# Experts of at most 64 rows: up products from packed rows, and halves folded and turned by one product

## The edit

For an expert of at most 64 rows there is now a path of its own (`few_expert`) on each of the three engines. The gathered rows of block 0 are also copied, high part and low part side by side (64 columns each), into the second half of `actT_hi`, and an up product uses these as one packed stationary operand: two products per 128 rows of weight where there were three. PSUM then holds the sums of the high part in partitions 0 to 63 and those of the low part in 64 to 127. ScalarE copies both banks whole to SBUF, and TensorE multiplies each 128 x 128 part of the copy with `both_halves` (two identities of 64, one above the other), in fp32, which adds the two halves and turns them in one product. Silu, gate, rounding and remainder then act on the turned form, 128 x 256 per panel. The former branch for few rows in the common path is removed.

```diff
+        both_halves = sb("both_halves", [P, HALF_P], scope=ffn)
...
-                        A(actT_hi[:, :, b * P:(b + 1) * P],
-                          ps[:, first_bank:first_bank + 2, :].rearrange("p c (k q) -> p (c k) q", q=P), ACT.Copy).then_inc(xg_hi_ready[b], 1)
+                        ins = A(actT_hi[:, :, b * P:(b + 1) * P],
+                          ps[:, first_bank:first_bank + 2, :].rearrange("p c (k q) -> p (c k) q", q=P), ACT.Copy)
+                        if b == 0:
+                            ins = A(actT_hi[:, :, P:P + HALF_P],
+                                    ps[:, first_bank:first_bank + 2, :].rearrange("p c (k q) -> p (c k) q", q=P)[:, :, 0:HALF_P], ACT.Copy)
+                        ins.then_inc(xg_hi_ready[b], 1)
...
+                        def few_expert():
+
+                            def round_at(i, loads, done):
+
+                                act.wait_ge(raw_loaded[i % RING], loads + (moe_loads[i % RING] + (i // RING + 1) * 16))
+                                act.wait_ge(split_used, done + i + 1)
+                                nc.scalar.copy(w_hi[:, i % SPLIT, :], w_raw[:, i % RING, :]).then_inc(split_hi, 1)
+
+                            def keep_both(to, held, last, done):
+
+                                act.wait_ge(split_used, done + (last + 1 + SPLIT))
+                                A(to[:, 0, :], bank(held), ACT.Copy).then_inc(fold_copied, 1)
+
+                            def silu_of(turned):
+                                act.wait_ge(gT_sent, turned)
+                                A(silu[:, 1, 0:2 * P], ps[:, FOLD_TURN, 0:2 * P], ACT.Silu).then_inc(silu_ready, 1)
+
+                            def gT_high(turned):
+                                act.wait_ge(gated_ready, turned)
+                                A(gT_hi[:, 0, :, 0:HALF_P], gated[:, 1, 0:2 * P].rearrange("p (c q) -> p c q", q=HALF_P),
+                                  ACT.Copy).then_inc(gT_hi_ready, 1)
+
+                            def places():
+                                act.wait_ge(place_sent, e + 1)
+                                A(place[:, 0, :], ps[:, 0, 0:SEQ], ACT.Copy).then_inc(place_copied, 1)
+                                act.wait_ge(place_copied, e + 1)
+                                A(place[HALF_P:P, 0, :], ps[0:HALF_P, 0, 0:SEQ], ACT.Copy).then_inc(place_ready, 1)
+
+                            loads0, done0 = act.snap(e * EXPERT.landed[0]), act.snap(e * EXPERT.n_split + moe_splits)
+                            panel_0 = act.snap(e * NP + moe_panels)
+                            act.sem_inc(xg_hi_ready[1], 1)
+                            round_at(3, loads0, done0)
+                            keep_both(silu, HW1, 1, done0)
+                            round_at(4, loads0, done0)
+                            places()
+                            round_at(5, loads0, done0)
+                            keep_both(gated, HW3, 3, done0)
+                            round_at(6, loads0, done0)
+
+                            def panel(loads, done, at, last):
+
+                                silu_of(at)
+                                round_at(7, loads, done)
+                                gT_high(at)
+                                keep_both(silu, HW1, 5, done)
+                                round_at(8, loads, done)
+                                round_at(9, loads, done)
+                                keep_both(gated, HW3, 7, done)
+                                if last:
+                                    return
+                                for i in (10, 11, 12):
+                                    round_at(i, loads, done)
+
+                            with act.Fori(1, NP - 1) as p:
+                                panel(act.snap(loads0 + (p - 1) * 16), act.snap(done0 + (p - 1) * PANEL_PIECES),
+                                      act.snap(panel_0 + p), False)
+                            loads6, done6 = act.snap(loads0 + (NP - 2) * 16), act.snap(done0 + (NP - 2) * PANEL_PIECES)
+                            panel(loads6, done6, panel_0 + (NP - 1), True)
+                            round_at(10, loads6, done6)
+                            round_at(11, loads6, done6)
+                            silu_of(panel_0 + NP)
+                            gT_high(panel_0 + NP)
+                            with act.If(e < EXPERTS - 1):
+                                round_at(12, loads6, done6)
+                                gathered_rows(0, e + 2, HW1)
+                                round_at(13, loads6, done6)
+                                round_at(14, loads6, done6)
+                            act.wait_ge(split_used, done0 + (EXPERT.n_split + SPLIT))
+                            A(hbuf[:, 0, 0:BANK], bank(0), ACT.Copy).then_inc(y_act, 1)
...
+                    TTn(both_halves[:, :], ident[:, 0:HALF_P], ident[:, HALF_P:P], ALU.add)
...
-                        nc.vector.tensor_copy(actT_lo[:, :, b * P:(b + 1) * P],
-                                              ps[:, first_bank:first_bank + 2, :].rearrange("p c (k q) -> p (c k) q", q=P)).then_inc(xg_lo_ready[b], 1)
+                        ins = nc.vector.tensor_copy(actT_lo[:, :, b * P:(b + 1) * P],
+                                                    ps[:, first_bank:first_bank + 2, :].rearrange("p c (k q) -> p (c k) q", q=P))
+                        if b == 0:
+                            ins = nc.vector.tensor_copy(actT_hi[:, :, P + HALF_P:2 * P],
+                                                        ps[:, first_bank:first_bank + 2, :].rearrange("p c (k q) -> p (c k) q", q=P)[:, :, 0:HALF_P])
+                        ins.then_inc(xg_lo_ready[b], 1)
...
+                        def few_expert():
+
+                            def rest_at(i, done):
+
+                                dve.wait_ge(split_hi, done + (i + 1 - RAW_PIECES))
+                                TTn(w_lo[:, i % SPLIT, :], w_raw[:, i % RING, :], w_hi[:, i % SPLIT, :].bitcast(F32),
+                                    ALU.subtract).then_inc(piece_used, 1)
+
+                            def gate_of(turned):
+                                dve.wait_ge(silu_ready, turned)
+                                TTn(gated[:, 1, 0:2 * P], silu[:, 1, 0:2 * P], ps[:, FOLD_TURN, 2 * P:4 * P], ALU.mult).then_inc(gated_ready, 1)
+
+                            def gT_low(turned):
+                                dve.wait_ge(gT_hi_ready, turned)
+                                TTn(gT_hi[:, 0, :, HALF_P:P], gated[:, 1, 0:2 * P].rearrange("p (c q) -> p c q", q=HALF_P),
+                                    gT_hi[:, 0, :, 0:HALF_P].bitcast(F32), ALU.subtract).then_inc(gT_lo_ready, 1)
+
+                            done0 = dve.snap(e * EXPERT.n_split + moe_splits)
+                            panel_0 = dve.snap(e * NP + moe_panels)
+                            dve.sem_inc(xg_lo_ready[1], 1)
+                            dve.sem_inc(fold_added, FOLDS)
+                            dve.sem_inc(packed_ready, 1)
+                            rest_at(3, done0)
+                            with dve.If(e > 0):
+                                add_rows(e)
+                            rest_at(4, done0)
+                            rest_at(5, done0)
+                            rest_at(6, done0)
+
+                            def panel(done, at, last):
+
+                                gate_of(at)
+                                rest_at(7, done)
+                                gT_low(at)
+                                rest_at(8, done)
+                                rest_at(9, done)
+                                if last:
+                                    return
+                                for i in (10, 11, 12):
+                                    rest_at(i, done)
+
+                            with dve.Fori(1, NP - 1) as p:
+                                panel(dve.snap(done0 + (p - 1) * PANEL_PIECES), dve.snap(panel_0 + p), False)
+                            pick_tokens(e + 1)
+                            done6 = dve.snap(done0 + (NP - 2) * PANEL_PIECES)
+                            panel(done6, panel_0 + (NP - 1), True)
+                            rest_at(10, done6)
+                            rest_at(11, done6)
+                            gate_of(panel_0 + NP)
+                            gT_low(panel_0 + NP)
+
+                            def keep_rows():
+                                dve.wait_ge(split_used, done0 + (EXPERT.n_split + SPLIT))
+                                nc.vector.tensor_copy(hbuf[:, 0, BANK:D], bank(1)).then_inc(y_dve, 1)
+
+                            with dve.If(e < EXPERTS - 1):
+                                rest_at(12, done6)
+                                gathered_rows(0, e + 2, 2)
+                                rest_at(13, done6)
+                                keep_rows()
+                                rest_at(14, done6)
+                            with dve.Else():
```

(101 more changed lines are left out.)

## The computation

```python
D_MODEL, SEQ, N_EXPERTS, TOP_K, D_FF_EXPERT = 1024, 256, 8, 2, 3584

def moe_swiglu(h, w_router, b_router, w1, w3, w2):
    xf = h.reshape(n_tok, d)
    logits = xf @ w_router + b_router
    top_logit, top_idx = lax.top_k(logits, TOP_K)
    top_w = jax.nn.softmax(top_logit, axis=-1)
    ...
    def expert_block(args):
        toks, e = args
        xb = xf[toks]
        return (jax.nn.silu(xb @ w1[e]) * (xb @ w3[e])) @ w2[e]
    ...
    y = y.at[row_tok].add(out * row_w[:, None])
```

## The kernel as it stood

| what | before |
|---|---|
| time, median of 3 runs (range) | 1779.9 us (1777.9 to 1781.67) |
| profiled execution, its span | 1779.2 us |
| TensorE products busy | 1695.2 us, 95% |
| TensorE weight loads busy | 1306.9 us, 73% |
| VectorE busy | 1375.4 us, 77% |
| ScalarE busy | 1026.8 us, 58% |
| bytes moved, mean rate | 502.24 MB, 282 GB/s |
| `w_hi` rounding, ScalarE (L755) | 333 x 1910 ns |
| `w_lo` remainder, VectorE (L1300) | 333 x 2290 ns |

### One profiled run, no edit

The page is one execution under the profiler, slowest core; times in us unless marked ns, Lnnn a source line. Parts: engine busy times, 40 slices in busy tenths (PEclk is TensorE's granted clock), DMA queues, the critical chain, the costliest instruction groups (busy, mean ns, idle before and its releaser), DMA issues.

```text
span 1779.2 us, 21351 instructions
## 1 busy us (share of the span) xinstructions
PE 1695.2 (95%) x7542; PEld 1306.9 (73%) x7543; DVE 1375.4 (77%) x1171; ACT 1026.8 (58%) x823; POOL 36.7 (2%) x40
## 2 busy tenths in 40 slices
PE   5999899999999898999999999999899999999995
PEld 2587758887677766777877778887677777787773
DVE  5686868676786886888888966656488889888887
ACT  1375433433465335777767765454477777777772
POOL 1100010000100000000000000000000000000000
PEclk9999999999999998999999999999999999999998
DMA  9885459774685246999999976666499999999992
GB/s 358 306 319 180 154 180 333 279 260 142 245 295 172 97 175 243 384 377 339 369 329 342 386 285 214 212 213 234 138 371 394 335 378 385 336 370 359 341 379 84
DMA packets 210530, 502.24 MB, mean 282 GB/s; under 512 B 9137, under 2 KB 13409, under 8 KB 210481
## 3 DMA queue, kind: packets, MB, share of 16 engines
q1 hardware_dynamic: 208770, 496.15, 77.5%
q0 software_dynamic: 1712, 5.43, 1.0%
HBM read 500.50 MB, written 1.05 MB: 282 GB/s over the span
## 4 chain that ended last, share of the span: by engine, by line
PE 84%; DVE 9%; issue 4%; DMA 2%; ACT 1%; DVEq 0%; SPq 0%; ACTq 0%
PE ps L1426 20%; PE ps L1428 19%; PE ps L1427 19%; PE ps L1432 5%; PE ps L1433 5%; PE ps L1437 4%; DVE w_lo L1300 3%; PE ps L1880 2%; PE ps L1953 2%; PE ps L1871 2%; PE ps L1925 2%; DMA w_raw<-in_w_mod_mix_dram 1%; DVE gates L1095 1%; DMA w_raw<-in_w_in_dram 1%; PE ps L1488 1%
## 5 line engine op out<-in xcount | busy, mean ns | idle before, releaser
L1300 DVE TENSOR_TENSOR w_lo<-w_raw,w_hi 128x2048 fp32r<-128x2048 f32 x333 | 757.9, 2290 | 197.3 <-ACT w_hi L755 195.4
L755 ACT CAST w_hi<-w_raw 128x2048 fp32r<-128x2048 f32 x333 | 635.9, 1910 | 199.7 <-PE ps L1433 107.3
L1426 PE MATMUL ps<-w_hi,actT_hi 128*128 128x512 f32 (+1 forms) x1464 | 584.2, 399 | 31.7 <-issue 11.2
L1428 PE MATMUL ps<-w_hi,actT_lo 128*128 128x512 f32 (+1 forms) x1464 | 567.3, 387 | 0.0
L1427 PE MATMUL ps<-w_lo,actT_hi 128*128 128x512 f32 (+1 forms) x1464 | 566.8, 387 | 0.0
L1426 PEld LDWEIGHTS ps<-w_hi,actT_hi 128*128 128x128 f32 x1464 | 277.0, 189 | 103.4 <-issue 26.6
L1428 PEld LDWEIGHTS ps<-w_hi,actT_lo 128*128 128x128 f32 x1464 | 276.9, 189 | 57.6
L1427 PEld LDWEIGHTS ps<-w_lo,actT_hi 128*128 128x128 f32 x1464 | 277.5, 190 | 55.2 <-issue 3.3
L878 DVE TENSOR_TENSOR w_lo<-w_raw,w_hi 128x2048 fp32r<-128x2048 f32 x81 | 185.4, 2290 | 91.3 <-ACT w_hi L498 91.0
L498 ACT CAST w_hi<-w_raw 128x2048 fp32r<-128x2048 f32 x81 | 154.5, 1909 | 112.0 <-PE ps L1428 98.8
L1432 PE MATMUL ps<-w_hi,gT_hi 128*128 128x512 f32 x448 | 183.3, 409 | 4.7 <-issue 1.9
(11 more groups left out here) (249 smaller groups left out, 1283.9 us busy)
## 6 DMA issues: line engine op xcount, KB each, us to landing
w_raw<-in_exp_w_dram SPq DMA_DIRECT2D x336, 1024.0 KB, 5.9
w_raw<-in_ffn_w_dram SPq DMA_DIRECT2D x33, 1024.0 KB, 5.3
w_raw<-in_w_mod_mix_dram SPq DMA_DIRECT2D x24, 1024.0 KB, 9.2
w_raw<-in_w_mod_ffn_dram SPq DMA_DIRECT2D x24, 1024.0 KB, 5.7
w_raw<-in_w_gate_dram SPq DMA_DIRECT2D x24, 1024.0 KB, 6.8
w_raw<-in_w_in_dram SPq DMA_DIRECT2D x14, 1024.0 KB, 6.4
w_raw<-in_w_out_dram SPq DMA_DIRECT2D x8, 1024.0 KB, 5.1
w_raw<-in_w_branch_c_dram SPq DMA_DIRECT2D x4, 1024.0 KB, 5.0
```

The costliest lines, as they stand in the source:

```text
L755: nc.scalar.copy(w_hi[:, i % SPLIT, :], w_raw[:, i % RING, :]).then_inc(split_hi, 1)
L1300: TTn(w_lo[:, i % SPLIT, :], w_raw[:, i % RING, :], w_hi[:, i % SPLIT, :].bitcast(F32), ALU.subtract).then_inc(piece_used, 1)
L1426: MM(to, hi, w_h, start=first, stop=False)
L1428: return MM(to, lo, w_h, start=False, stop=last)
```

## A guess before measuring

TensorE and VectorE, waiting on each other through three split buffers, set the 16.30 us panel; transfers come next. Savings of 21 us in panels and 7 us at expert boundaries gave 1752 us, range 1730 to 1772.

## Measured

Change in run time: -0.97%.

| what | after |
|---|---|
| time, median of 4 runs (range) | 1763.09 us (1757.26 to 1767.2) |
| ratio to the kernel before (95% interval) | 0.9903 (0.988 to 0.9925) |
| profiled execution: its time, its span | 1759.83 us, 1758.0 us |

The runs of after spread over 10 us, those of before over 4 us.

The account below looks back on a forecast made before the run.

Parts of the forecast that it names:

- TensorE stops being the limit and the next ones are close: Panels of experts with at most 64 rows: 3.5 us less TensorE work each; VectorE keeps 14.6 us, transfers need 15.6 to 15.9.
- 0.6 us more than the four turns: TensorE in each new panel: eight short fp32 products replace four turns, estimated to cost 0.6 us more.
- VectorE's work in a new panel at 14.6 us: VectorE per panel: only the gate gets shorter, 0.68 to about 0.42 us, so 14.6 us of work stays.
- the old panel's 64 products and turns on TensorE at 14.6 us: TensorE per old panel: 0.219 us per product, 686 in 150 us, so 64 products with turns take about 14.6 us.
- 0.6 us off each of 35 panels, 21 us: Panels of the five experts with at most 64 rows: each gets 0.6 us shorter, 35 panels, 21 us.
- the floor by transfers alone: Six loads per panel, 6.29 MB: at 395 to 404 GB/s a panel takes 15.6 to 15.9 us.
- 1.5 us off each expert at its ends, 7 us in all: Boundaries of the experts with at most 64 rows: 1.5 us saved per expert, 7 us in total.
- The doubled copies of gathered rows: Eight starts: the extra copies take about 1 us at each and were expected to be hidden.
- The strongest way to the other side: Three split buffers: bank copies and fold before refilling add 0.5 us per panel, about 1798 us; chance of slower 0.08.

## Looking back

### Why the prediction was right, and where its sum was not

**The main cause.** The kernel became faster because each panel of an expert with at most 64 rows has 48 products instead of 64. With the 16 products put back and all else as in the change, the kernel took 1820.7 us; without them 1763.1 us. The 57.6 us that this brings are mostly used up by the price of the new path itself: with the same number of products it is 41 us slower than the old one (1820.7 against 1780.0 us). What remains is about the measured 16.6 us. The time lies inside the predicted range, and the way was as forecast; the sum missed by 11 us, and three of its terms were mis-sized.

**TensorE stops being the limit and the next ones are close: right.** The old panels took 16.30 us each, in step with the loop through the three split buffers, and in 200 us of them ScalarE never waited for a transfer. The new ones begin at 14.88 us, so 1.42 of the 3.5 us taken from TensorE show. Two limits stand there, and each was shown on its own:

- *The chain through the fold.* The eight fp32 products that fold and turn take TensorE 1.70 us, ahead of the up piece that frees a split buffer; VectorE then waits 0.86 us in each panel. With half of them left out, and half of the transfers, a panel fell from 14.89 to 14.20 us and VectorE was busy for 14.04 of it. The prediction estimated 0.6 us more than the four turns; the turns held the next up product back by 0.36 us and the fold by 1.70, so it was 1.3 us.
- *The transfers.* 6.29 MB in 14.88 us would be 423 GB/s. The transfers gave 395 and 398 GB/s in the panels they held, and these took 15.59 and 16.18 us. The ring of six buffers is an advance that pays for the first short panels and is then used up. With half of every expert piece transferred all panels were short and the kernel took 1755.0 us, so 8 us went here. Halving the fold took 13.8 us off 25 panel steps (the five between the first six panels, in each of five experts) when transfers were halved, and 1.7 us when they were whole.

The Trainium skill's page "DMA: Bandwidth & Descriptors", section "Measured", gives 425 GB/s for one transfer of 16 MB and 341 GB/s for one of 1 MB, issued by GpSimd, on a core whose neighbour is idle. The traces here lie between the two: 1 MB pieces, issued by SyncE, several under way at once, at 385 to 398 GB/s.

Two readings were off without moving the sum. The prediction put VectorE's work in a new panel at 14.6 us by adding mean lengths; neighbouring records overlap a little, and by busy time it is 14.0 us. It put the old panel's 64 products and turns on TensorE at 14.6 us from a count of 686 products, of which 100 are short ones; at the 0.23 us from one product to the next that the timelines show, it is about 15 us.

**0.6 us off each of 35 panels, 21 us: the size and the number were off, in opposite ways.** By the traces the five steps between the first six panels of each such expert went from 407.4 to 380.8 us in total, 1.06 us for each of 25 steps. (The two traces differ by 21.2 us and the medians by 16.6, because the profiled execution of after was one of its two faster ones.) The average is more than the floor by transfers alone allowed, because the advance in the ring was left out of the sum. The number is less than 35, since the first and last panels of an expert do not run in the loop's rhythm: they lie in its ends.

**1.5 us off each expert at its ends, 7 us in all: wrong.** The rest of the span became 5.4 us longer (1371.8 to 1377.2 us), although TensorE does 32 products fewer at the ends of each such expert. The largest difference that the traces show there is one for which the prediction has no term. Ahead of the first product of the first and of the third of these experts TensorE stood still, with nothing to wait for that the profile shows ("issue"). Timeline of TensorE, before:

```profile
673.99 0.79 PE L1426 MATMUL ps<-w_hi,actT_hi 128*128 128x512 f32 x1 [5.71 <-issue]
...
1264.04 0.79 PE L1426 MATMUL ps<-w_hi,actT_hi 128*128 128x512 f32 x1 [5.51 <-issue]
```

After:

```profile
678.53 0.79 PE L1575 MATMUL ps<-w_hi,actT_hi 128*128 128x512 f32 x1 [10.46 <-issue]
...
1259.67 0.79 PE L1575 MATMUL ps<-w_hi,actT_hi 128*128 128x512 f32 x1 [8.37 <-issue]
```

The two pauses grew by 7.6 us together, more than the 5.4 by which the rest grew; without this the rest would be 2.2 us shorter, a third of the forecast. What made them longer stays open. With the products put back the rest was 1400.9 us. So the removed products gave 23.7 us there and the new path had cost 29.1, of which 13.7 are such pauses (11.2 us in the old trace, 25.0 in that run, with a third one). Seen at the ends besides are a pause of TensorE of 1.0 us until the bank's copy lets the first fold begin, the fold's 1.70 us, and a pause of 0.93 us before the next expert's first product, where the old kernel ran through. The doubled copies of gathered rows, which the prediction took for hidden, were not always so: with the products put back, TensorE's first product waited 1.8 us for VectorE's doubled copy at two of the starts of other experts. How much each of these costs was not tried one by one.

**A cost that the prediction did not see, and that turned out to be none.** In the new loop ScalarE loads an activation table in each pass, 1.28 us, where the loop now begins with a Silu and is entered after copies alone. It makes ScalarE look like the limit (14.20 us busy of 14.88). With the load taken out of the loop the early panels kept their 14.88 us and the kernel took 1767.9 us: the load runs while TensorE is at the up piece behind the fold. The Trainium skill says on the page "ScalarE activation tables: per-element evaluation and per-set limits", section "Table sets in the compiler and the runtime", that the back end places the loads per block; the traces agree, with one load in each of the loop's 25 passes, and one per expert once a Silu stands ahead of the loop.

**The strongest way to the other side**, that copies and fold tie the three buffers together more tightly and make a panel 0.5 us longer, was not seen in that form. With the products put back a panel did take 16.46 us against 16.30, but TensorE was busy for all of it, with 64 products and the fold of 1.70 us: that is TensorE's own work and not the tie. In the changed kernel the tie kept panels at 14.88 us where VectorE's work takes 14.0; it took away part of the gain and was no loss against 16.30. The 41 us that the new path costs at the old number of products lie mostly at the ends and not in the panels.

### What to carry to other kernels

When an engine is relieved, count what each of the others needs for the same loop and what its bytes need at the best rate that the trace shows; here the bytes needed 15.8 us at 398 GB/s and VectorE 14.04 us, against 16.30 us for the old step, so most of a cut by a quarter of the products could not show. A ring of buffers lets the first passes run faster than the transfers, so read several passes and not one. New steps between releasing a buffer and refilling it cost in each pass, and they cost again at each end of the loop: price a new path with the old amount of work first, then take the work away.

### What the runs showed of the hardware that was not expected

A busy engine need not be the limit even at 95%: ScalarE was busy for 14.20 of 14.88 us, and taking 1.28 us of table load away left the panel at 14.88 to 14.89 us. The load itself took 1.28 us and the Silu began 0.02 us after it; the Trainium skill's page "ScalarE: Activation LUTs", section "What ACT_TABLE_LOAD costs", counts a drain of 1.38 us beside the load, which is not seen as idle time behind the load here.

Between two experts TensorE stood still for 5.85 us in the run with half the transfers, though everything that the profile shows it to wait for had been delivered. Its granted clock then read 0.51 and 0.50, the lower of its two levels (1.2 GHz), until about 4 us after it went on, and then 1.00 again (2.4 GHz); this change of experts took 6.3 us longer than in the trace of the changed kernel, which has only a pause of 0.93 us there. At this place, ahead of the fourth of the experts of at most 64 rows, the old kernel's trace has no pause, and the six experiments have pauses of 4.55 to 8.97 us. The old kernel is not free of such pauses: it has the two of 5.71 and 5.51 us told above, which the new path has at 10.46 and 8.37.

In these stretches the queue of kind "instruction" moved packets: one in each of the old kernel's two pauses, three and two in those of the changed kernel, two in the pause with half the transfers, and none around the old kernel's change of experts without a pause. Loading of code would fit that, but no run tested it, so the cause stays open. The pauses would also go with the wider spread of the new kernel (10 us against 4): its runs of 1757.3 and 1759.8 us had a mean granted clock of 0.982 and 0.981, those of 1766.4 and 1767.2 us one of 0.977 and 0.978.
